# The front of a recurrence: 18 projection units from split factors, with two weight slots

**Trace summary.** The page is one execution under the profiler, slowest core; times in us unless marked ns, Lnnn a source line. Parts: engine busy times, 40 slices in busy tenths (PEclk is TensorE's granted clock), DMA queues, the critical chain, the costliest instruction groups (busy, mean ns, idle before and its releaser), DMA issues. The chain is left out here.

```text
span 2745.4 us, 42062 instructions
## 1 busy us (share of the span) xinstructions
PE 2484.5 (90%) x16354; PEld 1816.4 (66%) x16354; DVE 1195.3 (44%) x2423; ACT 748.2 (27%) x1341; POOL 124.3 (5%) x180
## 2 busy tenths in 40 slices
PE   8988987899999999999978699998978859999887
PEld 6648756799999999976867455444456745554443
DVE  1244979666666666653565311111137552111112
ACT  2123029544444444433233100000015321000000
POOL 1020000000000000000200000000002000000000
PEclk9999999999999999999989799999989979999999
DMA  6225420355555555546134399999962456999996
GB/s 205 101 72 204 154 78 0 121 188 188 184 184 189 191 185 183 185 178 239 64 127 148 151 428 427 427 428 426 428 236 100 184 192 266 425 428 426 427 428 280
DMA packets 130170, 650.32 MB, mean 237 GB/s; under 512 B 14179, under 2 KB 25190, under 8 KB 95590
## 3 DMA queue, kind: packets, MB, share of 16 engines
q1 hardware_dynamic: 126128, 640.86, 59.4%
q10 hardware_dynamic: 3910, 7.59, 0.8%
HBM read 642.12 MB, written 6.29 MB: 236 GB/s over the span
## 5 line engine op out<-in xcount | busy, mean ns | idle before, releaser
L480 PE MATMUL banks<-weight_ring,window_rows_T 128*64 128x256 f32 x2752 | 312.4, 381 | 35.9 <-DMA weight_ring<-in_moe_w_up 28.6
L3257 DVE COPY expert_hidden_T<-banks 128x256 f32<-128x256 f32 x64 | 27.2, 425 | 666.9 <-PE banks L3011 666.9
L480 PEld LDWEIGHTS banks<-weight_ring,window_rows_T 128*64 128x64 f32 x2752 | 204.0, 137 | 157.1 <-DMA weight_ring<-in_moe_w_up 39.5
L480 PE MATMUL banks<-peer_input_high,u_high 128*128 128x256 f32 x1024 | 290.2, 283 | 4.6 <-DVE u_low L1710 4.6
L480 PE MATMUL banks<-peer_input_high,u_low 128*128 128x256 f32 x1024 | 290.4, 284 | 0.0
L480 PE MATMUL banks<-peer_input_low,u_high 128*128 128x256 f32 x1024 | 290.4, 284 | 0.0
L1702 ACT ACTIVATE v_high<-v_of_key 128x1024 fp32r<-128x1024 f32 x128 | 135.7, 1060 | 270.2 <-PE banks L1678 270.2
L3223 ACT ACTIVATE expert_outputs<-banks 128x512 f32<-128x512 f32 x64 | 38.2, 597 | 614.8 <-PE banks L480 614.8
L480 PEld LDWEIGHTS banks<-peer_input_high,u_high 128*128 128x128 f32 x1024 | 196.7, 192 | 10.2 <-DVE u_low L1710 5.4
L1678 PE MATMUL banks<-v_high,gated_high 128*128 128x512 f32 x512 | 200.9, 392 | 0.0
L1678 PE MATMUL banks<-v_low,gated_high 128*128 128x512 f32 x512 | 200.7, 392 | 0.0
(11 more groups left out here) (470 smaller groups left out, 3834.1 us busy)
## 6 DMA issues: line engine op xcount, KB each, us to landing
weight_ring<-in_moe_w_gate SPq DMA_DIRECT2D x44, 2048.0 KB, 34.7
weight_ring<-in_moe_w_up SPq DMA_DIRECT2D x42, 2048.0 KB, 38.1
v_of_key<-in_peer_v_rows SPq DMA_DIRECT2D x128, 512.0 KB, 3.5
x<-in_peer_u_T SPq DMA_DIRECT2D x128, 512.0 KB, 4.4
weight_ring<-in_moe_w_down SPq DMA_DIRECT2D x24, 2048.0 KB, 38.3
more_weight_slots<-in_moe_w_up SPq DMA_DIRECT2D x20, 2048.0 KB, 37.2
more_weight_slots<-in_moe_w_down SPq DMA_DIRECT2D x20, 2048.0 KB, 36.3
gain_bias_h_T<-in_moe_w_gate SPq DMA_DIRECT2D x20, 2048.0 KB, 37.6
```

What stands on the lines that cost most here:

```text
L480: return k.nc.tensor.matmul(out, lhsT, rhs, start=start, stop=stop)
L3257: nc.vector.tensor_copy(b.hid_T[:, e % 2, :, :].rearrange("p m n -> p (m n)"), k.ps[:, TURN_BANK, 0:2 * P]).then_inc(k.turned_copied.up(), 1)
```

**Starting point.**

| what | value |
|---|---|
| median of three runs | 2747.05 us (2744.45 to 2748.82) |
| the profiled execution | 2747.12 us, span 2745.4 us |
| TensorE busy, whole span | 2484.5 us (90%) |
| front, 1228.7 to 1261.6 us: PE, DVE, ACT busy | 29.15, 10.04, 5.85 us |
| front, 1261.6 to 1290.3 us: PE, DVE, ACT busy | 28.70, 5.54, 10.77 us |
| front, 1290.3 to 1324.3 us: PE, DVE, ACT busy | 34.00, 17.66, 13.08 us |
| high part of 128x1024 on ScalarE, elsewhere in the kernel | 1060 ns |
| low part of 128x1024 on VectorE, elsewhere in the kernel | 1225 ns |

**Computes.**

```python
def mixer_ab(x, w_in, mu, ...):            # x: 256 x 1024
    p = x @ w_in                           # 1024 x 2816
    shifted, pu, pv = split(p)             # 1792, 512, 512 columns
    shifted = shifted + mu * (token_shift(shifted) - shifted)
    y_a = rwkv7_mix(shifted, ...)          # r, k, v, decay and rate, gates; then the recurrence
    y_b = spatial_gating(gelu(pu), gelu(pv), ...)   # norm of pv, causal mix of tokens, times pu
    return concat(y_a, y_b) @ w_out
```

**Patch.** All 18 units are computed from split factors. The input `hT` is split in four pieces of two channels; the weights of a token-major pair of units are split in four pieces, those of a feature-major unit as one piece, 22 pieces `n` in all, each 128x1024, in four buffers. The two units of a token-major pair run together, piece by piece. The pieces of later units are made on ScalarE and VectorE between the element-wise work, four units ahead. Unit 6 moves ahead of the gating products. The parts' memory comes out of the ring: two slots during the front and the recurrence, and three more after it. Seven small loads move from ScalarE's queue to the sync engine's.

```diff
+FRONT_SLOTS = 2
...
-        self.streams = [WeightStream(self, n) for n in (FIRST_SLOTS, SLOTS)]
+        self.streams = [WeightStream(self, n) for n in (FIRST_SLOTS, FRONT_SLOTS)]
...
+        x_high, x_low = (sb(f"rw_inputs_{n}", [P, DC, S], F32R, ctx=c) for n in ("high", "low"))
+        BUFS = 4
+        w_high, w_low = (sb(f"rw_weights_{n}", [P, BUFS, 1024], F32R, ctx=c) for n in ("high", "low"))
...
             def _(pe):
+                def token_units(half):
+                    for i in range(4):
+                        n = 4 * half + i
+                        both = [(c, tt, k.ps[:, 2 * half + tt, :], slice(tt * P, (tt + 1) * P))
+                                for c in range(2) for tt in range(NT)]
+                        pe.wait_ge(k.weights_high.sem, k.weights_high.at(n + 1))
...
+                        for c, tt, ps, tok in both:
+                            mm(k, ps, x_high[:, 2 * i + c, tok], high(n)[:, c, :], i == 0 and c == 0, False)
...
+                        for c, tt, ps, tok in both:
+                            mm(k, ps, x_low[:, 2 * i + c, tok], high(n)[:, c, :], False, False)
+                        pe.wait_ge(k.weights_low.sem, k.weights_low.at(n + 1))
+                        for c, tt, ps, tok in both:
+                            last = mm(k, ps, x_high[:, 2 * i + c, tok], low_part(n)[:, c, :], False, i == 3 and c == 1)
+                            if i == 3 and c == 1:
+                                last.then_inc(k.products.up(), 1)
...
                 def unit(u):
-                        for kk_ in range(DC):
-                            last = mm(k, ps[:, 0:S], w[:, kk_, c0:c0 + P], hT[:, kk_, :], kk_ == 0, kk_ == DC - 1)
+                    pe.wait_ge(k.weights_high.sem, k.weights_high.at(n + 1))
+                    for ch in range(DC):
+                        mm(k, ps[:, 0:S], high(n)[:, ch, :], x_high[:, ch, :], ch == 0, False)
+                        mm(k, ps[:, 0:S], high(n)[:, ch, :], x_low[:, ch, :], False, False)
+                    pe.wait_ge(k.weights_low.sem, k.weights_low.at(n + 1))
+                    for ch in range(DC):
+                        last = mm(k, ps[:, 0:S], low_part(n)[:, ch, :], x_high[:, ch, :], False, ch == DC - 1)
                     last.then_inc(k.products.up(), 1)
...
-                for u in range(6):
-                    unit(u)
+                token_units(0)
+                token_units(1)
+                unit(4)
+                unit(5)
+                unit(6)
                 gating(0)
                 gating(1)
-                unit(6)
                 lora(0, 0, k.sg_gated, 4)
...
             def _(act):
+                def weight_high(n):
+                    if n in (0, 4) or (n >= 8 and tile_of(n - 4) != tile_of(n - 5)):
+                        k.stream.wait_landed(act, tile_of(n - 4) if n >= 8 else t0 + n // 4)
+                    if n in (4, 5, 6, 8, 9, 10):
+                        act.wait_ge(k.pieces_used.sem, k.pieces_used.at(n - 3 - n // 8))
+                    elif n >= 7:
+                        act.wait_ge(k.products.sem, k.products.at(max(2, n - 7)))
+                    nc.scalar.activation(high(n), raw(n), ACT.Copy).then_inc(k.weights_high.up(), 1)
...
                 def scaled(u):
...
+                    if u + 8 < 22:
+                        weight_high(u + 8)
...
+                for i in range(4):
+                    input_high(i)
+                    weight_high(i)
+                for n in (4, 5, 6):
+                    weight_high(n)
                 for u in range(4):
                     act.wait_ge(k.products.sem, k.products.at(u + 1))
                     nc.scalar.activation((pv, pu)[u // 2][:, u % 2, :], k.ps[:, u % 6, :],
                                          ACT.Gelu_apprx_tanh).then_inc(k.unit_scaled.up(), 1)
-                    if u == 2:
-                        act.wait_ge(k.shift_ready.sem, k.shift_ready.at(1))
-                        nc.scalar.activation(var[:, :], var[:, :], ACT.Sqrt).then_inc(k.act_step.up(), 1)
+                    if u == 1:
+                        for n in (7, 8, 9, 10):
+                            weight_high(n)
+                weight_high(11)
+                act.wait_ge(k.shift_ready.sem, k.shift_ready.at(1))
+                nc.scalar.activation(var[:, :], var[:, :], ACT.Sqrt).then_inc(k.act_step.up(), 1)
...
             def _(dve):
+                def weight_low(n):
+                    dve.wait_ge(k.weights_high.sem, k.weights_high.at(n + 1))
+                    v.tensor_tensor(low_part(n), raw(n), high(n), ALU.subtract).then_inc(k.weights_low.up(), 1)
...
                 def shifted(u):
...
+                    if u + 8 < 22:
+                        weight_low(u + 8)
...
                 v.tensor_scalar(var[:, :], var[:, :], 1.0 / P, 1e-5, ALU.mult, ALU.add).then_inc(k.shift_ready.up(), 1)
+                for n in (9, 10, 11):
+                    weight_low(n)
                 dve.wait_ge(k.act_step.sem, k.act_step.at(1))
...
         rwkv_and_gating(k, tiles, hT, hT, spare)
+        k.stream.more_slots(sb("weight_ring_rest", [P, SLOTS - FRONT_SLOTS, SLOT], ctx=c))
```

More of the change, by code:

```diff
@@ L180, in fewer_slots @@
     def fewer_slots(self):
-        del self.rings[1:]
+        del self.rings[2:]
         n = sum(r.shape[1] for r in self.rings)
@@ L275, in __init__ @@
         self.weights_low = signal("weights_low")
+        self.pieces_used = signal("pieces_used")
         self.scores_ready = signal("scores_ready")
@@ L1902, in rwkv_front, with raw @@
         freed = {t0: 2, t0 + 1: 4, t0 + 2: 6, t0 + 3: 10, t0 + 4: 14, t0 + 5: 18}
+        shape_of = lambda flat_, n: flat_.rearrange("p (c n) -> p c n", c=2 if n < 8 else DC)
+        high, low_part = (lambda n, w=w: shape_of(w[:, n % BUFS, :], n) for w in (w_high, w_low))
+        def raw(n):
+            if n < 8:
+                return k.stream.view(t0 + n // 4, DC, 512)[:, 2 * (n % 4):2 * (n % 4) + 2, :]
+            u = n - 4
+            cols, c0 = (256, (u - 4) * P) if u < 6 else (512, (u - 6) % 4 * P)
+            return k.stream.view(tile_of(u), DC, cols)[:, :, c0:c0 + P]
         with k.stage() as block:
@@ L1906, in _, with load @@
             def _(sp):
+                def load(dst, src):
+                    sp.dma_start(dst, src).then_inc(k.small_loaded.up(16), 16)
+                a, n = k.const_at[RW_SHAPES[0]][0], shapes.shape[1]
+                for i, name in enumerate(("sg_ln_g_2", "sg_ln_b_2")):
+                    load(gain_rows[:, i, :], k.dram[name].rearrange("a g n -> (a g n)").partition_broadcast(P))
+                load(wT[:, :, :], k.dram["sg_ws_T"])
+                load(low[0:64, :], k.dram["rw_w2_2"].rearrange("a p n -> (a p) n"))
+                load(low[64:128, :], k.dram["rw_a2_2"].rearrange("a p n -> (a p) n"))
+                load(g2[:, :], k.dram["rw_g2_2"].rearrange("a p n -> (a p) n"))
+                load(shapes[:, :], k.dram["consts"][:, a:a + n])
                 k.stream.prefetch(sp, t0 + 6, t0, freed, 18)
@@ L1920, in _ @@
             def _(pe):
+                def token_units(half):
[4 more added lines that the diff above has]
+                        pe.wait_ge(k.weights_high.sem, k.weights_high.at(n + 1))
+                        if half == 0:
+                            pe.wait_ge(k.inputs_high.sem, k.inputs_high.at(i + 1))
+                        for c, tt, ps, tok in both:
+                            mm(k, ps, x_high[:, 2 * i + c, tok], high(n)[:, c, :], i == 0 and c == 0, False)
+                        if half == 0:
+                            pe.wait_ge(k.inputs_low.sem, k.inputs_low.at(i + 1))
+                        for c, tt, ps, tok in both:
[5 more added lines that the diff above has]
+                                last.then_inc(k.products.up(), 1)
+                        if i < 3:
+                            last.then_inc(k.pieces_used.up(), 1)
                 def unit(u):
-                    t = tile_of(u)
-                    if u in (0, 2, 4, 6, 10, 14):
-                        k.stream.wait_landed(pe, t)
+                    n = u + 4
                     if 6 <= u < 10:
@@ L1929, in unit @@
                     ps = k.ps[:, u % 6, :]
-                    if u < 4:
-                        w = k.stream.view(t, DC, 512)
-                        for kk_ in range(DC):
[L1933 to L1937, removed]
-                            last = mm(k, ps[:, 0:S], w[:, kk_, c0:c0 + P], hT[:, kk_, :], kk_ == 0, kk_ == DC - 1)
+                    pe.wait_ge(k.weights_high.sem, k.weights_high.at(n + 1))
[5 more added lines that the diff above has]
+                        last = mm(k, ps[:, 0:S], low_part(n)[:, ch, :], x_high[:, ch, :], False, ch == DC - 1)
                     last.then_inc(k.products.up(), 1)
@@ L2078, in _, with input_high @@
             def _(act):
[L2079 to L2088, removed]
+                def input_high(i):
```

(20 more changed lines are left out.)

**Forecast.** TensorE was taken to set the time in the front; late tiles (6 and 4 us) and colder restarts (3), less 6 given back, came to about +7 us: 2754 us, 8 times in 10 within 2740 to 2763.

**Outcome.** The kernel needs nearly the same time, 0.31% more.

The changed kernel takes 2756.41 us (median of 9 runs, 2753.1 to 2758.0), the kernel before beside it 2747.32 us (9 runs, 2744.45 to 2750.6): ratio 1.0031, 95% interval 1.0021 to 1.0042, so about 8.5 us slower (the two medians lie 9.1 us apart). The profiled execution took 2757.57 us with a span of 2755.8 us.

A forecast was written before the change was run, and what follows sets the result against it.

The forecast's parts named there:

- The gain on TensorE: Front, 1232 to 1324 us: split-factor units of 5.44 and 2.88 us take about 13.5 us off TensorE.
- The tile of units 6 to 9: Issued only after the four token units, it holds ScalarE before the gating root; unit 7 starts about 6 us later.
- The tile of units 14 to 17: It waits for unit 9, and ScalarE meets it ahead of the key norms' square root: about 4 us more.
- Colder restarts: TensorE restarting colder after the gaps in the front costs an estimated 3 us.
- units 7 to 17 give back: In the front, units 7 to 17 recover 6 us of the delay.
- The recurrence and all later stages keep their lengths.: After the front, the recurrence and every later stage take as long as before; no time added or saved.
- The way to the other side: Tiles land early enough or ScalarE's queue hides them; most of 13.5 us shows: 2737 us; faster by over 0.2%: 0.22.

**Why the prediction was right, and which term was too small.**

The time was forecast slower, 2754 us, for the reason that the runs show; 2756.41 us were measured.

The main cause: ScalarE, which works its list in order, waits for two weight tiles that two slots let in only when the units before them are done. The square root of the gating norm and that of the key norms stand behind these waits, and TensorE behind the roots; in the gaps the granted clock falls, and the products behind them are slow. With only the order changed, so that the roots go first, the kernel took 1.0003 of the time before in place of 1.0031; with the two tiles cut to an eighth, in the old order, 1.0003 too. That is about 7.7 of the 8.5 us. Of the 9.2 us by which the reordered front was shorter in the profile, 5.4 were TensorE's busy time, which a higher clock shortened, and 3.8 its idle time. Two slots alone, with f32 products, cost nothing that was measured (1.0002, 0.9992 to 1.0011).

Point by point:

- **The gain on TensorE**, 13.5 us from 4 x 1.43 + 14 x 0.56. Right as full-clock work: 0.227 us a product of 512 columns, 2.88 us a unit of 256. (The 0.56 is 3.44 - 2.88, with eight f32 products of 0.43 us; with the 3.5 us that the forecast names it would be 0.62.) Only 2.4 us of it reached the busy time, because the lower clock took back an estimated 11.1 us.
- **The tile of units 6 to 9.** Forecast: landed 7.8 us after its issue, gating 16.5 us after the token units, unit 7 about 6 us late. Measured: 7.8 us, 16.3 us (1258.1 to 1274.4), and unit 7 at 1282.3 us against 1275.8, 6.5 us late. But 1.8 us of this are the lower clock: the small products ahead of unit 7 took 3.75 us in place of 1.99. Without that, by an estimate, the waits would have made unit 7 4.7 us late.
- **The tile of units 14 to 17**, forecast at about 4 us: the spread of the norms waited 3.3 us. A wait of 1.4 us before the sum of squares was not forecast; it stayed at 1.42 us with the order changed and with the two tiles cut to an eighth, so the late tiles do not make it.
- **Colder restarts**, an "estimated 3 us", given without a working: this term was mis-sized. TensorE was busy an estimated 11.1 us longer than at the clock of before. Where it waited for nothing, the lower clock cost 1.8 us in the small products ahead of unit 7, 2.2 in unit 7 (5.1 us, not 2.9), 0.6 in the spread of the norms (2.61 us, not 1.99) and 2.4 in unit 12 (5.3 us, not 2.9): 7.0 us on the path. The measured sum is then 4.7 us for unit 7 as late as the waits alone make it, 1.4 + 3.3 for the later waits, 7.0 for the clock, less 6.2 that units 7 to 17 give back: 10.2 us, where the front was 10.0 us late at its end; the forecast had 6 + 4 + 3 - 6. 117 spare products that kept TensorE busy through the gaps moved the out-projection 5.9 and 6.8 us forward in two profiles, but the medians only by 1 to 3 us, so 3 us is too small by the traces and not refuted by the medians. The Trainium skill, "TensorE: Matmul & The Clock Gate", section "HAM oscillation — how this bites in real kernels", describes the same: a wait for a transfer lets the clock fall, and the next tile's products start cold. The trace agrees: behind the gap of 3.06 us the products first came every 0.213 us, at full clock every 0.120.
- **How near 2754 came to 2756.41** is in part luck: the two late tiles were forecast at 6 + 4 us and came to 4.7 + 3.3, the clock was forecast at less than half of what the trace shows, and the two errors partly cancel.
- **"The recurrence and all later stages keep their lengths."** From the first product of the last small group in the front to the out-projection it is 65.5 us in both profiles (1334.76 to 1400.31, 1344.81 to 1410.34). The later weight stream, which starts with fewer tiles in its slots, showed no loss: from the out-projection to the end of the span it was 1345.1 us before and 1345.5 after. That does not hold of every execution. In the profiled executions of the variants the same later code took longer, 1348.9 us with the order changed, 1349.0 with the two tiles cut to an eighth, 1347.0 and 1348.0 with 117 spare products in the gaps, 1347.3 with the order changed and 52 spare products. So what a front gains in a profile is not all gained in the span; why is not shown.
- **The way to the other side**, that ScalarE's list would hide the tiles, did not happen as the kernel stands. With the order changed and 52 spare products in the gaps that stayed, it comes into reach: 0.9989 (0.9980 to 0.9998).

The work of making 22 high and 22 low parts is not what costs: the reordered kernel makes them all. A piece of it is on the path, though: low parts ahead of the gating results leave TensorE 3.37 us idle in the reordered kernel.

Not tried: a third slot during the front, other places for the low parts, and the two reorderings one at a time.

**What to carry to other kernels.**

Before a product is made cheaper with parts that another engine makes, follow that engine's list: a part whose transfer is late holds all that stands behind it, and here two short roots behind two tiles cost about 7.7 us. Put the instructions on which the chain hangs ahead of the one that waits for memory, or make the transfer early enough; either was worth that much here. And count a gap on TensorE twice when it is long enough for the granted clock to fall: once as idle time, and once in the products behind it.

**What the runs showed that was not expected.**

- The lower clock was nearly as large as the added idle time: an estimated 11.1 against 12.2 us, and in one stretch of 28.6 us the granted clock was 0.70 where it had been 1.00. Behind one gap of 3.03 us it stayed at 0.50 for 7.9 us, though TensorE was busy for 7.5 of them.
- Useless work made a kernel faster: 52 spare products in four gaps took the reordered kernel from 1.0003 (0.9993 to 1.0012) to 0.9989 (0.9980 to 0.9998), and its front from 110.1 to 105.8 us in the profiles.
- A tile of 2 MB lands in 7.6 us with two slots and in 18.6 us (median) with five, where four tiles were issued within 5 us; nothing but the first unit waited for that longer time.
